# A hybrid decoder step on eight cores: small loads split, block 1 begun earlier, and the state-space history's inputs and tables set at the end of the attention, with token tiles in pairs

## The chip, the cores and the metric

The kernel runs on the 8 cores of one Trainium2 chip, each with its own share of the work and nothing exchanged between them. The metric is the device time in microseconds (us) of the slowest core. Lower is better. All traces here are of one profiled execution, on the slowest of its cores (core 2 before the change).

## What is computed

One layer of a decoder with three groups of heads side by side: a gated linear recurrence (RG-LRU) with a short convolution, a complex diagonal state-space model (S5), and a dilated window attention. It is evaluated for a prompt of 4096 tokens and for 8 samples of 8 tokens.

```python
hN = rms_norm(x, p['norm_g'])
z = hN @ p['w_in']
xa, ga, u, gb, q, k, v, gc = jnp.split(z, SPLITS, axis=-1)
xc, conv_new = causal_conv(xa, conv_buf, p['conv_w'], p['conv_b'])
ha, h_last = rg_lru(xc, h0, ...)
ya = ha * jax.nn.silu(ga)
yb, s_re, s_im = s5_ssm(u, s0_re, s0_im, ...)      # x_t = a * x_(t-1) + B u_t, y = C x + d u
...
yc = combine_dilations(outs).reshape(n, t, D_ATT) * jax.nn.silu(gc)
y = jnp.concatenate([rms_norm(ya, ...), rms_norm(yb, ...), rms_norm(yc, ...)], axis=-1)
x = x + y @ p['w_out']
```

Each core owns 512 of the 4096 prompt tokens (OWN) and one sample. It computes the projection of all 3584 tokens before its own (HIST, zero-padded on the left) as well, since recurrence, state and keys need them.

## The kernel before, in words

The program is four stages, one after the other, each a block in which every engine has its own list of instructions written out by hand; engines meet only on semaphores. Between stages all engines meet at a barrier (line 61).

**project** (0 to about 604 us). The tokens go through in 16 blocks b of 256 (TB), then the sample, then the own tokens again for the gates. float32 products are made of three reduced-precision ones, so inputs and weights are split into a high part (ScalarE: `x_high`, `weight_hi`) and a low part (GpSimd or VectorE: `x_low`, line 598 or 1040; `weight_lo`). For block b TensorE does three `channels(b, c)` (the recurrence's input, 24 products each), `gates(b - 1, c)` between them, then `tokens(v)` for its two tiles of 128 tokens, with `spread_rows(b + 1)` (line 795) after the first tile. `spread_rows` turns the RMS factors of the next block into a row; its result is copied by ScalarE in `copy_row`. `gates`, `spread_rows` and `turn` share one PSUM bank and go in turns (`take_turn`): each waits until the one before it was copied out. ScalarE does, per block, the gate functions and first taps, the next `x_high`, `squares(b + 2)`, `copy_row(b + 1)`, `rms_root(b + 2)` and the copies of the token tiles (`copy_out`, line 931). All loads are issued by SyncE in one list; `load_x(b)` waits until the block before was split (one buffer `x_raw`), `load_tokens(b)` until the squares of the block before are made. Eight small loads (identity, conv weights, vectors, gate weights, start flags, states, QK gains) count on one semaphore `ini`, on which TensorE waits before the tokens of block 0, ScalarE before the softplus of the recurrence's rate, and VectorE before it spreads the RMS factors. The token tiles' first 256 columns, u, are stored to the DRAM scratch `u_all`.

**attend** (about 609 to 693 us). Twelve tiles u, three dilation levels of four. TensorE scores tile u, turns the weights of tile u - 2 and multiplies them with v (`weigh`). GpSimd first makes the state weights (line 1356, 128x2048), then gathers the keys of tiles 4 to 11 (lines 1486, 1488); it has nothing after tile 11. SyncE loads v two tiles ahead (`load_v`), parts of the sample's cache, and stores each tile's output. Scratch buffer `kT` (keys) is read for the last time by the gather of tile 11.

**ssm** (693 to 824 us with its second part, `ssm_gate`). The state before the own tokens comes from the history: for each of 16 groups a table of powers (made by VectorE, lines 2005 to 2008, turned by TensorE, line 1823) is multiplied with the inputs u of 28 tiles of 128 tokens (`history(p)`, line 1847, for 8 pairs of groups), and VectorE weights the 28 results with the tile's factor and adds them (lines 2022, 2023, 2025). VectorE also makes `rr` (lines 1719 to 1722, `out_of_state`), GpSimd the rotations `cs` (line 1772) and its half of `rr`, and the sample's attention runs between (`scores`, `lows`, `exps`, `normalise`, `turn`, `spread`, `values`). A lower block-triangular matrix `dm` is put together by eight loads within SBUF (line 1751). After the last `history`, `into_state`, `into_frame`, `prompt_state`, `through` and `out` follow in a chain.

**project_out** (824 to 898 us): the joined and normalised outputs times `w_out`.

Of the kernel before, what the change touches and what calls it, by code (L numbers as in the profile page):

```python
# [23 lines left out]
P = 128  # L24
# [365 lines left out]
def project(nc, t, keep, early):  # L390
    with ExitStack() as ctx:
# [87 lines left out]
        gain_loaded, ini, set_up = f.sem("gain_loaded"), f.sem("ini"), f.sem("set_up")  # L479
# [7 lines left out]
        x0_hi, x0_lo = f.sem("x0_hi"), f.sem("x0_lo")  # L487
# [32 lines left out]
        def wait_split(eng, b):  # L520
# [3 lines left out]
            elif 1 <= b < POOL_LOWS:  # L524
                eng.wait_ge(split_pool, b)
# [80 lines left out]
        def _(sp):  # L606
# [23 lines left out]
            def store_z(v):  # L630
# [11 lines left out]
                sp.dma_start(t["u_all"][v * P:v * P + n, :], first).then_inc(z_stored[s], 16)  # L642
# [29 lines left out]
            load_tokens(0)  # L672
            load_x(1)
            sp.dma_start(keep["ident"][:], t["identity"]).then_inc(ini, 16)
            sp.dma_start(cw[:], t["conv_w"]).then_inc(ini, 16)
            sp.dma_start(vec[:], t["lru_vec"]).then_inc(ini, 16)
            sp.dma_start(wg[:], t["w_gates"]).then_inc(ini, 16)
            sp.dma_start(start[:], t["start"]).then_inc(ini, 16)
            sp.dma_start(xa_s[:, :, 0:CONV_W - 1], t["state_conv"]).then_inc(ini, 16)
            sp.dma_start(h_s[:], t["state_lru"]).then_inc(ini, 16)  # L680
            sp.dma_start(qk_gain[:], t["qk_gain"].rearrange("(o d) -> o d", o=1).broadcast_to([P, 2 * D_ATT])).then_inc(ini, 16)
            load_tokens(1)
            load_tokens(2)
# [4 lines left out]
            for b in range(OWN_S + 1):  # L688
# [16 lines left out]
                if b + 2 < HB:  # L705
                    load_x(b + 2)
# [32 lines left out]
        def _(pe):  # L739
# [23 lines left out]
            def gates(b, c):  # L763

                pe.wait_ge(conv_done, LT * b + c + 1)
# [23 lines left out]
            def spread_rows(b):  # L789

                pe.wait_ge(rs_spread, b + 1)
# [18 lines left out]
            for b in range(OWN_S + 1):  # L810
# [46 lines left out]
        def _(act):  # L857
# [102 lines left out]
            act.wait_ge(ini, 16 * 8)  # L960
            act.wait_ge(set_up, 2)

            act.activation(lam[:, 0], vec[:, 3], ACT.Abs).then_inc(lam_act, 1)
            act.wait_ge(lam_act, 1)
            act.activation(lam[:, 0], lam[:, 0], ACT.Exp, scale=-1.0).then_inc(lam_act, 1)
            act.wait_ge(lam_act, 2)
# [1981 lines left out]
```

## Time and profile before

| | us |
|---|---|
| median of 3 runs | 903.68 |
| the runs | 901.57, 903.68, 919.25 |
| the profiled execution | 899.84 |
| its span, core 2 | 898.1 |
| spans of the 8 cores | 891.7 to 898.1 |
| TensorE busy | 788.0 (88%) |
| VectorE busy | 542.5 (60%) |
| ScalarE busy | 454.7 (51%) |
| GpSimd busy | 268.1 (30%) |
| granted TensorE clock, mean | 0.933 |

The span is the time from the first to the last instruction of the slowest core; the profiled execution's own time is 1.7 us more. Engines are named PE (TensorE), DVE (VectorE), ACT (ScalarE), POOL (GpSimd), SP (SyncE) in the rows. A busy share over the whole span mixes four stages with different limits, so each stage is read by itself.

### The profile page before, as it was taken

What the parts mean: (1) busy time and instruction counts of PE and PEld (TensorE: products, weight loads), DVE (VectorE), ACT (ScalarE), POOL (GpSimd) and SP (SyncE); (2) the same over time, 40 slices, a digit from 0 to 9 for tenths busy, and PEclk for the clock granted to TensorE, in tenths of its full rate; (3) what the DMA queues carried; (4) which work ended last, traced back from release to release, by engine and by line L of the source; (5) the groups of instructions that cost most, each with busy time, mean ns of one, the idle gap of its engine ahead of it and who ended that gap; (6) DMA issues with size and microseconds to landing.
All of it is one profiled execution on the core that took longest, in us unless ns stands there. A gap on an engine that the chain in (4) does not pass through costs nothing. (4 is left out here: it accounts for less than half of the span.)

```text
span 898.1 us, 13522 instructions; the slowest of 8 cores (891.7 to 898.1 us)
## 1 busy us (share of the span) xinstructions
PE 788.0 (88%) x4989; PEld 648.0 (72%) x4989; DVE 542.5 (60%) x1079; ACT 454.7 (51%) x881; POOL 268.1 (30%) x444
## 2 busy tenths in 40 slices
PE   4589999999999999999999999948997398794897
PEld 4579988888888888888887587716874263673683
DVE  4257887564655745746737661366653689757854
ACT  5688888374473463562544642537652311066431
POOL 0222223700388888810000000038430952000300
PEclk9889999999999999999999999978988699796899
DMA  8546543312313304313062320057784701802232
GB/s 258 152 136 182 192 166 106 109 63 85 126 50 107 127 19 138 103 39 104 1 188 90 103 63 30 16 159 223 220 274 111 201 1 27 241 7 54 87 90 115
DMA packets 53454, 102.49 MB, mean 114 GB/s; under 512 B 10618, under 2 KB 39506, under 8 KB 50554
## 3 DMA queue, kind: packets, MB, share of 16 engines
q1 hardware_dynamic: 53388, 101.63, 36.8%
q8 instruction: 39, 0.64, 0.3%
q14 instruction: 27, 0.22, 0.1%
HBM read 81.39 MB, written 19.62 MB: 112 GB/s over the span
## 5 line engine op out<-in xcount | busy, mean ns | idle before, releaser
L781 PE MATMUL tok_ps<-w_hi,x_hi 128*128 128x512 f32 (+2 forms) x512 | 201.4, 393 | 9.2 <-DMA qk_gain<-in_qk_gain 6.9
L782 PE MATMUL tok_ps<-w_lo,x_hi 128*128 128x512 f32 (+2 forms) x512 | 195.1, 381 | 0.0
L783 PE MATMUL tok_ps<-w_hi,x_lo 128*128 128x512 f32 (+2 forms) x512 | 194.2, 379 | 0.0
L758 PE MATMUL ch_ps<-x_hi,w_hi 128*128 128x256 f32 (+1 forms) x432 | 130.8, 303 | 13.9 <-DVE w_lo L1031 11.4
L759 PE MATMUL ch_ps<-x_lo,w_hi 128*128 128x256 f32 (+1 forms) x432 | 123.6, 286 | 0.0
L760 PE MATMUL ch_ps<-x_hi,w_lo 128*128 128x256 f32 (+1 forms) x432 | 123.4, 286 | 0.0
L781 PEld LDWEIGHTS tok_ps<-w_hi,x_hi 128*128 128x128 f32 (+1 forms) x512 | 96.4, 188 | 30.8 <-issue 7.7
L931 ACT ACTIVATE z<-tok_ps,rs 128x1024 f32<-128x1024 f32 (+2 forms) x38 | 33.9, 908 | 159.1 <-PE tok_ps L783 126.0
L783 PEld LDWEIGHTS tok_ps<-w_hi,x_lo 128*128 128x128 f32 (+1 forms) x512 | 96.3, 188 | 21.9 <-issue 0.6
L782 PEld LDWEIGHTS tok_ps<-w_lo,x_hi 128*128 128x128 f32 (+1 forms) x512 | 96.7, 189 | 20.9 <-issue 0.6
L1079 DVE SCALAR_TENSOR_TENSOR xc<-yaT_xa,few,xc 128x256 f32<-128x256 f32 x144 | 81.1, 567 | 31.3 <-ACT xc L900 27.9
L758 PEld LDWEIGHTS ch_ps<-x_hi,w_hi 128*128 128x128 f32 x432 | 83.7, 194 | 15.6 <-DVE x_lo L1191 9.3
L759 PEld LDWEIGHTS ch_ps<-x_lo,w_hi 128*128 128x128 f32 x432 | 84.0, 194 | 0.8
L760 PEld LDWEIGHTS ch_ps<-x_hi,w_lo 128*128 128x128 f32 x432 | 83.5, 193 | 0.0
L1356 POOL TENSOR_TENSOR s_wv<-s_x,s_un 128x2048 f32<-128x2048 f32 x2 | 7.3, 3670 | 208.1 <-PE tok_ps L783 208.0
L768 PE MATMUL turns_ps<-xc,w_gates 128*128 128x256 f32 x192 | 51.6, 392 | 13.1 <-ACT qT_gates L908 11.5
L598 POOL TENSOR_TENSOR x_lo<-x_raw,x_hi 128x2048 fp32r<-128x2048 f32 x6 | 27.5, 4590 | 111.3 <-ACT x_hi L875 111.3
L1166 DVE COPY kT_stage<-turns_ps 128x384 f32<-128x384 f32 (+1 forms) x21 | 11.3, 537 | 69.1 <-PE turns_ps L807 69.0
L1072 DVE TENSOR_TENSOR yaT_xa<-ch_ps,rs_row 128x256 f32<-128x256 f32 x48 | 19.7, 419 | 52.1 <-PE ch_ps L760 52.1
L768 PEld LDWEIGHTS turns_ps<-xc,w_gates 128*128 128x128 f32 x192 | 33.3, 191 | 18.1 <-issue 12.9
L1629 ACT ACTIVATE p<-p,o 128x256 f32<-128x256 f32 (+1 forms) x72 | 33.7, 469 | 20.9 <-DVE o L1601 20.9
L907 ACT ACTIVATE qT_gates<-turns_ps,few 128x256 f32<-128x256 f32 (+1 forms) x51 | 23.2, 455 | 31.5 <-PE turns_ps L768 31.4
(374 smaller groups left out, 1613.6 us busy)
## 6 DMA issues: line engine op xcount, KB each, us to landing
x_tok<-in_x_tok SPq DMA_DIRECT2D x32, 512.0 KB, 5.3
x_raw<-in_xT SPq DMA_DIRECT2D x15, 1024.0 KB, 7.0
w_ring<-in_w_hist SPq DMA_DIRECT2D x11, 384.0 KB, 5.6
mid_u_all<-z SPq DMA_DIRECT2D x32, 128.0 KB, 2.1
s_cache<-in_w_out SPq DMA_DIRECT2D x8, 512.0 KB, 10.2
mid_v_all<-z SPq DMA_DIRECT2D x20, 192.0 KB, 2.2
mid_kT_all<-kT_stage SPq DMA_DIRECT2D x20, 192.0 KB, 2.8
v_tiles<-mid_v_all SPq DMA_DIRECT2D x20, 192.0 KB, 5.3
```

The lines of the kernel that those rows point to most:

```text
L598: nc.gpsimd.tensor_tensor(lo(b), x_raw[:], hi(b).bitcast(F32), ALU.subtract).then_inc(split_pool, 1)
L758: pe.matmul(out, w_hi[:, k, cols], xh[:, k, 0:n], start=(k == 0), stop=False)
L759: pe.matmul(out, w_hi[:, k, cols], xl[:, k, 0:n], start=False, stop=False)
L760: last = pe.matmul(out, w_lo[:, k, cols], xh[:, k, 0:n], start=False, stop=(k == KT - 1))
L768: last = pe.matmul(gate_ps[:, m, 0:width(b)], wg[:, m, c], conv_out(b, c), start=True, stop=True)
L781: pe.matmul(out, xh, w_hi[:, k, c0:c1], start=(k == 0), stop=False)
L782: pe.matmul(out, xh, w_lo[:, k, c0:c1], start=False, stop=False)
L783: last = pe.matmul(out, xl, w_hi[:, k, c0:c1], start=False, stop=(k == KT - 1))
L907: act.activation(r[:, c, 0:n], gate_ps[:, 0, 0:n], ACT.Tanh, scale=0.5, bias=vec[:, 1, c:c + 1]).then_inc(r_out, 1)
L931: act.activation(z[0:n, s, 0:cols], tok_ps[0:n, v % 2].rearrange("p g n -> p (g n)")[:, 0:cols], ACT.Copy, scale=rs[0:n, rs_col(v):rs_col( ...
L1079: op = v.scalar_tensor_tensor(conv_out(b, c), conv_in(b, c, k), cw[:, c, k:k + 1], conv_out(b, c), ALU.mult, ALU.add)
L1629: act.activation(rows, rows, ACT.Exp, scale=-1.0, bias=o[:, s, D_ATT + h:D_ATT + h + 1], accum_out=o[:, s, D_ATT + HEADS + h:D_ATT + HEADS ...
```

## The change

It does this, by stage:

- **Small loads.** `ini` is split into four semaphores: `ident_loaded` (identity; TensorE waits before `spread_rows(0)`), `small_loaded` (five small ones; ScalarE before its first taps, VectorE before its first convolution), `wg_loaded` (gate weights; TensorE before `gates(0, 0)`) and `qk_gain_loaded` (VectorE in block 5). Identity, conv weights and vectors are issued ahead of `load_x(1)`, the QK gains after `load_x(2)`.
- **Block 1.** The low part of block 1 moves from GpSimd to VectorE (`x_low(1)`, semaphore `x1_split`), straight after block 0's RMS factors; `load_x(2)` is issued in the prologue, before `load_tokens(2)`. VectorE copies block 0's channels before it waits for the squares of block 1. The softplus moves behind block 0's taps (ScalarE) and convolutions (VectorE).
- **History inputs.** u of the 28 history tiles is stored to a scratch `u_hist` of layout (partition, tile, column), and loaded at the end of the attention, in four parts of 896 KB: two ahead of v of tile 10, one behind it, one behind v of tile 11. They lie where `kT` was.
- **History tables.** GpSimd makes the powers table at the end of the attention, and with it a second one, of the tile before (`table_far`). Six small steps (128x256) come ahead of tile 9's keys, three steps of 128x2048 and twelve of 128x512 behind the keys of tile 11.
- **Paired tiles.** `history(p)` multiplies even tiles with `table_far` and odd ones with the table and adds both in PSUM: 4 products of 224 columns in place of 2 of 448, and VectorE weights and adds 14 results in place of 28. Both tables are turned at the beginning of ssm, 8 turns a round, ScalarE copying one half and VectorE the other.
- **Order in ssm.** The history comes first; the turns of the weights, `out_of_state`, and the sample's steps are placed between pairs. GpSimd's last step waits for the last `history` product in place of the `dm` loads; ScalarE waits for these before it squares ya.

```diff
-            for b in range(1, POOL_LOWS):
+            for b in range(2, POOL_LOWS):
...
-                sp.dma_start(t["u_all"][v * P:v * P + n, :], first).then_inc(z_stored[s], 16)
+                u_out = t["u_hist"][:, v] if v < HT else t["u_all"][v * P - HIST:v * P - HIST + n, :]
+                sp.dma_start(u_out, first).then_inc(z_stored[s], 16)
...
             load_tokens(0)
+            sp.dma_start(keep["ident"][:], t["identity"]).then_inc(ident_loaded, 16)
+            sp.dma_start(cw[:], t["conv_w"]).then_inc(small_loaded, 16)
+            sp.dma_start(vec[:], t["lru_vec"]).then_inc(small_loaded, 16)
             load_x(1)
...
             load_tokens(1)
+            load_x(2)
+            sp.dma_start(qk_gain[:], ...).then_inc(qk_gain_loaded, 16)
             load_tokens(2)
...
-                    pe.wait_ge(set_up, 2)
-                    pe.wait_ge(ini, 16 * 8)
...
             rms_mean(0)
-            v.wait_ge(ini, 16 * 8)
             v.wait_ge(set_up, 2)
...
             rms_spread(0)
+            x_low(1)
...
+                if b == 0:
+                    for c in range(LT):
+                        copy_channel(b, c)
+                    rms_mean(1)
+                    rms_spread(1)
+                    v.wait_ge(small_loaded, 16 * 5)
+                    convolve(b, 0)
+                    convolve(b, 1)
...
+def history_tables(nc, pool, keep, hist, down_w, tabled):
...
+    tt(near, part(down_c[:, 0], "c", every), part(down_b[:, 0], "b", every), ALU.mult)
+    tt(far, part(down_c[:, 1], "c", every), part(down_b[:, 1], "b", every), ALU.mult)
+    tt(near, near, far, ALU.add)
+    for g in range(0, GROUPS, n):
+        gs = slice(g, g + n)
+        tt(far[:, gs], part(down_c[:, 0], "c", gs), part(down_w[:, 0], "b", gs), ALU.mult)
+        tt(temp, part(down_c[:, 1], "c", gs), part(down_w[:, 1], "b", gs), ALU.mult)
+        tt(far[:, gs], far[:, gs], temp, ALU.add)
...
+                if tile is not None and tile.u == len(TILES) - 2:
+                    sp.wait_ge(k_copied, len(TILES) - len(TILES) // 3)
+                    load_history(sp, t, hist, 0, 2)
                 if tile is not None and tile.u >= SLOTS:
                     sp.wait_ge(pv_done, tile.u - SLOTS + 1)
                     load_v(sp, t, early, tile)
+                if tile is not None and tile.u == len(TILES) - 2:
+                    load_history(sp, t, hist, 2, 3)
+                if tile is not None and tile.u == len(TILES) - 1:
+                    load_history(sp, t, hist, 3, 4)
...
                 for n in range(2):
                     g = 2 * p + n
-                    last = pe.matmul(pair_ps[p % 2][:, n, 0:HT * GC], table[:, g], uh[:, :, g * GC:(g + 1) * GC], start=True, stop=True)
+                    out, u = pair_ps[p % 2][:, n, 0:HM * GC], uh[:, :, g * GC:(g + 1) * GC].rearrange("p (m x) e -> p x m e", x=2)
+                    pe.matmul(out, table_far[:, g], u[:, 0], start=True, stop=False)
+                    last = pe.matmul(out, table[:, g], u[:, 1], start=False, stop=True)
...
+            turn_tables(0)
+            turn_tables(1)
+            pe.wait_ge(hist["uh_loaded"], 64)
+            history(0)
+            turn_tables(2)
+            history(1)
+            turn_tables(3)
+            sample.scores(pe, 0)
+            history(2)
+            sample.scores(pe, 1)
...
+            history(5)
...
             sample.turn(pe)
+            history(6)
             sample.values(pe)
             pe.matmul(s1_ps[:, 0:GROUPS], turn_i[:], x0..., start=True, stop=True).then_inc(xi_done, 1)
             history(7)
...
+            copy_far(0)
+            copy_far(1)
             history(0)
+            copy_far(2)
+            history(1)
+            copy_far(3)
             sample.lows(v, 0)
+            v.wait_ge(sample.q_masked, PAIRS)
+            out_of_state(v, v, 0, keep["qT_gates"], RR_RE, rr_re, ALU.add)
             sample.lows(v, 1)
+            history(2)
+            history(3)
             sample.lows(v, 2)
+            history(4)
             sample.normalise(v)
+            history(5)
             sample.spread(v)
-            for p in range(4, HPAIRS):
+            for p in range(6, HPAIRS):
                 history(p)
```

## Rows read from the trace of the kernel before

**Rows 1.** Windows by stage: start:end, length, busy (count) per engine, clock, DMA share, GB/s.

```profile
0.00:65.00 65.00, 39.82 (x238) 37.74 (x239) 25.45 (x62) 43.26 (x75) 9.53 (x8) 0.89 0.61 181
65.00:604.00 539.00, 516.48 (x2944) 440.66 (x2942) 328.30 (x610) 296.94 (x513) 172.79 (x382) 0.98 0.30 98
604.00:693.00 89.00, 72.96 (x1009) 59.20 (x1009) 46.55 (x194) 47.76 (x173) 37.78 (x21) 0.88 0.72 215
693.00:800.00 107.00, 82.07 (x486) 57.48 (x487) 83.25 (x95) 26.42 (x42) 39.82 (x30) 0.83 0.38 102
```

**Rows 2.** Timeline of TensorE in blocks 0 and 1: start, us, instruction, [idle before, releaser].

```profile
31.16 0.55 PE L781 MATMUL tok_ps<-w_hi,x_hi 128*128 128x256 f32 x1 [6.95 <-DMA qk_gain<-in_qk_gain]
...
42.16 0.36 PE L758 MATMUL ch_ps<-x_hi,w_hi 128*128 128x256 f32 x1 [2.37 <-DVE yaT_xa L1072]
...
64.80 0.61 PE L795 MATMUL turns_ps<-ident,rs_wide 128*128 128x128 f32 x4
```

**Rows 3.** Timeline of ScalarE in the same stretch.

```profile
24.63 1.89 ACT L875 ACTIVATE x_hi<-x_raw 128x2048 fp32r<-128x2048 f32 x1
...
37.26 1.05 ACT L881 ACTIVATE x_tok<-x_tok 128x1024 f32<-128x1024 f32 x1
...
56.69 1.91 ACT L875 ACTIVATE x_hi<-x_raw 128x2048 fp32r<-128x2048 f32 x1 [2.89 <-DMA x_raw<-in_xT]
```

**Rows 4.** Timeline of SyncE's issues: the tokens of blocks 1 and 2.

```profile
22.20 17.60 SPq L628 DMA_DIRECT2D x_tok<-in_x_tok  x4
```

**Rows 5.** DMA issues up to 80 us: count, KB each, median us to landing.

```profile
x_tok<-in_x_tok SPq DMA_DIRECT2D x10, 512.0 KB, 6.6
```

**Rows 6.** Timeline of GpSimd in the attention and in ssm.

```profile
614.03 3.68 POOL L1356 TENSOR_TENSOR s_wv<-s_x,s_un 128x2048 f32<-128x2048 f32 x1
...
658.91 3.70 POOL L1486 COPY k_tiles<-kT 128x640 f32<-128x640 f32 x3 [1.37 <-PE s_ps L1511]
...
704.76 1.76 POOL L1772 TENSOR_TENSOR s_uT<-s_cs,s_turns 128x256 f32<-128x256 f32 x1
...
711.37 0.69 POOL L1772 TENSOR_TENSOR s_cs<-s_cs,s_uT 128x256 f32<-128x256 f32 x1
...
714.41 1.18 POOL L1772 TENSOR_TENSOR s_cs<-s_cs,s_uT 128x512 f32<-128x512 f32 x1
```

**Rows 7.** Timelines of SyncE and TensorE at the attention's end.

```profile
677.94 13.70 SPq L1466 DMA_DIRECT2D mid_o_all<-o  x12
...
684.90 0.32 PE L1546 MATMUL o_ps<-v_tiles,pT 128*32 128x64 f32 x8 [1.80 <-DMA v_tiles<-mid_v_all]
```

**Rows 8.** Windows of 3 us at the attention's end, columns as in rows 1.

```profile
672.00:675.00 3.00, 3.00 (x84) 1.79 (x68) 1.78 (x11) 0.80 (x4) 0.00 (x0) 0.58 1.02 364
```

**Rows 9.** Timeline of TensorE in ssm.

```profile
716.45 6.16 PE L1847 MATMUL s_pair<-s_uh,s_table_h 128*128 128x448 f32 x8 [13.37 <-DMA s_uh<-mid_u_all]
...
751.94 8.59 PE L2363 MATMUL s_s<-s_cache,s_place 128*48 128x384 f32 x26 [0.84 <-DVE s_place L2410]
...
770.77 7.09 PE L1858 MATMUL s_pair<-s_uT,s_wv 128*128 128x65 f32 x32 [6.04 <-DVE s_chunked L2023]
...
782.51 3.68 PE L1858 MATMUL s_pair<-s_uT,s_wv 128*128 128x65 f32 x32
```

**Rows 10.** VectorE in ssm: two groups by form (busy, mean ns, idle), then its timeline.

```profile
L2025 DVE TENSOR_REDUCE s_chunked<-s_chunked 128x64 f32<-128x1792 f32 x8 | 25.3, 3166 | 0.3
L2022 DVE TENSOR_TENSOR s_chunked<-s_pair,s_turns 128x896 f32<-128x896 f32 x8 | 8.6, 1080 | 10.0 <-PE s_pair L1847 9.8
...
700.56 1.80 DVE L1719 TENSOR_TENSOR s_rr<-s_bc,s_pw 128x1280 f32<-128x1280 f32 x1
...
709.26 1.53 DVE L1722 TENSOR_TENSOR s_rr<-s_rr,s_lags_z 128x1024 f32<-128x1024 f32 x1
...
773.82 0.17 DVE L2042 COPY s_x0i<-s_s 128x16 f32<-128x16 f32 x1
```

**Rows 11.** Timeline of SyncE in ssm: the loads that put `dm` together.

```profile
744.82 6.79 SPq L1751 DMA_DIRECT2D s_u_dm<-s_lags_z  x8
```

More of the change, by code:

```diff
@@ new lines, in history_tables, with tt, part @@
+def history_tables(nc, pool, keep, hist, down_w, tabled):
+    steps = [0]
+    def tt(out, a, b, op):
+        if steps[0]:
+            pool.wait_ge(tabled, steps[0])
+        nc.gpsimd.tensor_tensor(out, a, b, op).then_inc(tabled, 1)
+        steps[0] += 1
+    down_c, down_b = keep["tables"]["down_c"], keep["tables"]["down_b"]
+    near, far = tokens_down(hist["table_h"]), tokens_down(hist["lags_z"])
+    n = PICK // P
+    temp = hist["turn_pick"][:].rearrange("p (g b c) -> p g b c", g=n, b=TBL)
+    def part(x, of, gs):
+        count = gs.stop - gs.start
+        if of == "c":
+            return x[:, gs].rearrange("p g (o c) -> p g o c", o=1).broadcast_to([P, count, TBL, CH])
+        return x[:, gs].rearrange("p g (b o) -> p g b o", o=1).broadcast_to([P, count, TBL, CH])
+    every = slice(0, GROUPS)
+    tt(near, part(down_c[:, 0], "c", every), part(down_b[:, 0], "b", every), ALU.mult)
[6 more added lines that the diff above has]
+        tt(far[:, gs], far[:, gs], temp, ALU.add)
@@ L1479, in _ @@
                 s = tile.u % SLOTS
+                if tile.u == len(TILES) - 3:
+                    table_of_tile_before(nc, pool, keep, down_w, shift, shifted)
                 if tile.u >= len(TILES) // 3 + SLOTS:
@@ L1634, in _, with ssm @@
             visits(visit)
-STAGE_LHS, STAGE_TABLE, STAGE_U, STAGE_LAG = 0, 8, 12, 16
-STAGES = 20
+STAGE_LHS, STAGE_U, STAGE_LAG = 0, 8, 12
+STAGES = 16
 FOUR = 4
 HPAIRS = GROUPS // 2
-def ssm(nc, t, keep, late):
+HM = HT // 2
+def ssm(nc, t, keep, late, hist):
     with ExitStack() as ctx:
@@ L1819, in turn_weights, with turn_tables @@
                 return last
-            def turn_table(out, k):
-                for n in range(FOUR):
-                    last = pe.transpose(out[:, n * P:(n + 1) * P], table[:, (k - STAGE_TABLE) * FOUR + n], keep["ident"][:])
-                return last
+            def turn_tables(b):
+                if b:
+                    pe.wait_ge(near_out, b)
+                    pe.wait_ge(far_out, b)
+                for x, (of, done) in enumerate(((table, near_done), (table_far, far_done))):
+                    for n in range(FOUR):
+                        last = pe.transpose(stage_ps[:, x, n * P:(n + 1) * P], of[:, b * FOUR + n], keep["ident"][:])
+                    last.then_inc(done, 1)
             def turn_u(out, k):
@@ L2771, in program @@
             late["o_stored"] = [late[f"o_stored{j}"] for j in range(UNROLL)]
-            attend(nc, t, keep, late, early)
-        ssm(nc, t, keep, late)
+            hist = history_places(nc)
+            hist["uh_loaded"] = stay.sem("uh_loaded")
+            attend(nc, t, keep, late, early, hist)
+        ssm(nc, t, keep, late, hist)
         project_out(nc, t, keep, late)
```

226 lines of the change are left out of this document (127 added, 99 removed).

## The prediction

> **What bounds the kernel now.** I read the stages first, each by itself [rows 1]. Up to 65 us TensorE is busy for only 39.8, while the DMA engines are 61% busy: the start waits for loads. From 65 to 604 TensorE is busy 516 of 539 us: whatever is gained before 65 is handed on to the end of this stage, nothing in it is worth much by itself. In the attention (604 to 693) no engine is full, and the DMA engines are busiest (0.72). In ssm (693 to 800) VectorE is busy 83 of 107 us and TensorE 82, at a mean clock of 0.83.
>
> Then the waits of each weak stage. At the start TensorE stands 6.95 us for the QK gains, the last of the eight small loads [rows 2], although the product that it starts then needs none of them; ScalarE stands 2.89 us for x of block 2 in the middle of the gate functions on which TensorE waits [rows 3]. In ssm TensorE stands 13.37 us for the history inputs, starts `history` at 716.45 and at half clock, and VectorE's last `history` step ends where line 2042 starts, at 773.82 [rows 9, 10]. From about 719.8 (716.45, half of the 6.16 us of the first two pairs, and the latency) to there VectorE has practically no gap: it is the bound, and its 25.3 us of reductions (8 of 3.17) and two times 8.6 of products are the bulk [rows 10].
>
> **Start (small loads, block 1).** TensorE's last product of block 0's channels ends 6.95 us before 31.16, at 24.2. Nothing holds the tokens then: they need the u weights' split and block 0, both done. I follow the new chain. Tokens 0, the row of RMS factors, tokens 1 and the first channels of block 1 take TensorE from 24.2 to about 33 (before, the channels began at 42.16 [rows 2]). ScalarE splits block 1 from 24.63 [rows 3], so VectorE's low part (GpSimd's moved to it, about 2.4 us by 1.08 for 896 columns [rows 10]) is out at about 29, ahead of need, and x of block 2 is issued at 29 and there by about 36: the 2.89 us wait goes. What is late next is the tokens' squares. Block 1's tokens are issued at 22.2, as before [rows 4], and land, after 6.6 us and a busy queue [rows 5], near 30; two squares of 1.05 [rows 3] end at 32.2; only then are block 2's tokens issued, they land 6.6 later at 38.9, their squares end at 41.2, the row copy at 41.6. `gates(0, 0)` waits for this copy through `take_turn`, and behind it on TensorE are the other channels of block 1. So TensorE gets a new wait of about 6.5 us before these gates and 1.5 before `spread_rows(1)`, in place of 6.95, 2.37 and, later, 2.89. From there both engines run as before: root, two copies, a table load, gate functions from 45.4, no wait for x, second `spread_rows` of the stage's block 1 at about 54.7. It was at 64.80 [rows 2]. That is 10.1 us, and the plain sum of the two load waits is 9.8. I take **10 us off**; ends: 7 (only the first wait goes, ScalarE eats the rest) and 12 (the 2.37 goes too). The three small loads now ahead of x of block 1 can move its landing by a microsecond; ScalarE took it without any wait at 24.63, so part of that is covered. The softplus and the QK gains' scaling are a few instructions of 0.2 to 0.4 us beside waits; nil. The store of u to another layout has the same 128 rows of 1 KB; nil.
>
> **Attention.** GpSimd: six steps of 128x256 ahead of tile 9's keys. One costs 0.69 alone and 1.76 beside VectorE's two-input work [rows 6], so 4 to 11 us; GpSimd idles ahead of each of the last gathers (1.37 us before tile 11's [rows 6]), and SLOTS lets it run a tile ahead of the scores: nil to 1 us for TensorE, and tile 11's keys end at about 664 in place of 662.6 [rows 6]. Behind them three steps of 128x2048 at 3.7 to 4.5 and twelve of 128x512 at 1.1 to 1.2 [rows 6]: 12 + 14 = 26 us, ending at about 690. The stage ends today with SyncE's stores at 691.6 [rows 7]: just covered, and the first thing uncovered if they are slower. DMA: 1.8 MB go ahead of v of tile 10, 0.9 behind it. The queues are full up to 675, at 364 GB/s [rows 8], so these 2.7 MB take 7.4 us more, to 682.4; v of tile 11 (1 MB, 2.7 us, issued at 677) then lands at 686 to 688, and TensorE starts on it at 684.90 today [rows 7]; v of tile 10 costs about 1 us and is inside this. I take **2.5 us on**, between 0 and 10 (all 3.67 MB at that rate).
>
> **ssm.** Times from the stage's start (693 today [rows 1]). Two rounds of table turns and copies, then `history(0)` on TensorE at half clock: VectorE starts on pair 0 at about 7.5, where today it starts at 26.8. One pair costs VectorE 1.08 + 1.08 + 3.17 = 5.3 us today [rows 10]; with half the elements the two products are 0.55 to 0.6 and the reduction 1.66: 2.75, eight of them 22. Into the chain come `out_of_state`, hidden today in the load wait from 700.56 to 710.8 (six instructions [rows 10], 10.3 us), and two copies behind pair 0 (0.65 each, by the 1.08 for 896 columns). The sample's steps stay: 80.8 - 26.8 - 8 x 5.3 = 11.6 us. Together 7.5 + 22 + 10.3 + 1.3 + 11.6 = 52.7. New waits: TensorE's product of pair 7 is queued behind the sample's `values` (8.59 us, [rows 9]), these behind `spread`, and `normalise` behind ScalarE's copies; I get pair 7 out of TensorE at +59, VectorE done at +62. So 9 us of VectorE's saving turn into these waits, and 80.8 - 62 = 19 us remain. Then the clock: today TensorE idles 6.04 us before `into_state`, and two of them take 7.09 us against 3.68 for the same later at full clock [rows 9]; it will have been busy right before, so 2.5 of these 3.4 us are won. The powers table (VectorE's work up to 700.56 today) was in the shadow of the load wait: nothing for its removal by itself. Sixteen more turns are inside the 7.5.
>
> Cover needed here: `dm` must be loaded before `into_frame(0)` at +62.8. GpSimd's half of `rr` starts when the turns of u are done, which I put at +36 (TensorE's list up to there, step by step at the durations of rows 9), its zeroing ends at +51, the eight loads take 6.8 us to issue [rows 11] and land by +59. That leaves 4 us. GpSimd's rotations must be ready by +33, else they push the same chain: they start at about +7 to +10 and take some 12 us alone, with part of them beside `out_of_state`.
>
> Here a rule bears: by the Trainium skill ("SBUF — State Buffer", Who interferes with whom) a VectorE instruction with two SBUF inputs and a GpSimd instruction that reads SBUF exclude each other, the later one blocks whole. This trace agrees, 0.69 against 1.76 us for the same step [rows 6]. By the rule as by the row the steps beside `out_of_state` end with it, at +28, and the sum is the same.
>
> So ssm gives **21.5 us off**; ends: 12 (`dm` or the rotations late by 9) and 26 (the waits around `values` half as long). The 24 us of `ssm_gate` and the output projection have their loads earlier than needed and keep their times.
>
> **Sum.** -10 + 2.5 - 21.5 = -29. The profiled execution has 899.84, its span 898.1, and would become 871; the median of the runs is 903.68, 3.8 above the profiled one, and would become **874**.
>
> **Rivals.**
> - *GpSimd's tables end the attention (slower).* If the 26 us stretch as the small step did beside VectorE, by 1.76/0.69 = 2.55, they take 66 and end at 730, 38 later than the stores: -10 + 38 - 21.5 = +6.5, 910 us. It decides from a factor of about 2.1 on. For it: the stretch is in the trace [rows 6]. Against: VectorE's work in the attention reads scores and turned weights from PSUM, and GpSimd's 128x2048 steps beside the same work took 3.68 [rows 6]. By the skill's rule above there is no lock with one SBUF input. 3%.
> - *The history loads hold up v.* v of tiles 10 and 11 come behind everything and the stores behind that: +8, and 2 more for the first loads of ssm: -21.5, 882 us. For it: queues full [rows 8], TensorE already waits for v [rows 7]. Against: from 604 to 693 the queues are 0.72 busy [rows 1], with most of the free part at the end. 15%.
> - *Another chain in ssm.* `dm` or the rotations come 8 to 10 us later than I have them: 882 us. For it: 4 us of slack only. Against: what starts them lies before VectorE's bulk, not behind it. 15%.
> - *ScalarE keeps the start.* The new wait before `gates(0, 0)` is longer, 5 us gained: 879 us. 12%.
> - *It does only half:* the pairs cost VectorE more than half, or TensorE's waits eat them, and the end gives 8: 888 us. 7%.
>
> **How the numbers follow.** Forecast 48%, the rivals as above. What a measurement can tell from no change is 2%, 18 us, a limit of 885.6. Faster than that: the forecast, most of three rivals: 0.86. Within 2%: 0.11. Slower: the table rival stretched further, 0.03. The range 863 to 888 takes the good ends (-12, 0, -26 give 866, with some room for the medians) and all the rivals but the first.
>
> **What would show it.** Right: TensorE's gap before the first tokens gone and a gap of 6 us before the first gates; the second row spreading of block 1 near 55; the barrier before ssm 7 to 8 us earlier on the clock of the run; first history product of ssm near +5; reductions of 1.7 us; line of the state's start copies near +62; `into_state` at 1.8 each. Wrong: GpSimd the last at the attention's end; v of tile 11 later than 3 us; VectorE waiting for the `dm` loads before `into_frame`; or TensorE gaps of 2 us and more in the blocks after 65 us, which would give the start's gain back.

## The result and the profile after

Median of 4 runs after the change: 891.96 us (890.11 to 953.71), beside 908.88 for 4 runs of the kernel before in the same session (901.57 to 919.25). The ratio is 0.9849, 95% interval 0.9807 to 0.9891: 1.5% faster, less than the 2% that the prediction took as what can be told from no change, though the interval lies below 1. Forecast were 874 us (about 3.3%) and a range of 863 to 888. The kernel before stands 5 us higher here than in the three runs that the forecast started from, but this is not the miss: 0.9849 of 903.68 is 890, outside the range as well. Comparisons leave disturbed executions out, of the changed kernel the one of 953.71, and of the profile of no_start below the disturbed half of the cores (0 to 3). The profiled execution took 892.9, its span is 891.1 on core 5 (877.7 to 891.1 over the eight cores).

Before and after are profiled on different slowest cores (2 and 5), and the cores differ by up to 13 us. So I set the same six events side by side on all eight cores and took means:

| us, mean of 8 cores | before | after | difference | forecast |
|---|---|---|---|---|
| second `spread_rows` of block 1's stage, at | 61.7 | 57.6 | -4.1 | -10 |
| first score of the attention, at | 607.6 | 604.9 | -2.7 | -10 |
| attention, up to ssm's first instruction | 83.7 | 89.7 | +6.0 | +2.5 |
| ssm, up to the copy for the state's start | 79.5 | 66.2 | -13.3 | -19 |
| from there to ssm's last copy (`xe`) | 24.7 | 21.9 | -2.8 | -2.5 |
| gate and output, up to the end of VectorE's last instruction | 95.9 | 95.7 | -0.2 | 0 |
| end of VectorE's last instruction | 891.4 | 878.4 | -13.0 | -29 |

The spans end 3.9 us behind that last instruction in both; their means are 895.3 and 882.3, 13 us apart as well.

Windows by stage on core 5 (start:end, length, busy and count of PE, PEld, DVE, ACT, POOL, clock, DMA share, GB/s), answering to [rows 1]:

```profile
0.00:65.00 65.00, 43.09 (x293) 41.41 (x294) 35.32 (x75) 46.24 (x82) 5.22 (x7) 0.89 0.73 202
604.00:700.00 96.00, 79.93 (x1008) 63.02 (x1008) 46.87 (x192) 47.53 (x173) 67.14 (x41) 0.78 0.82 239
700.00:793.00 93.00, 81.38 (x535) 64.87 (x536) 64.65 (x96) 26.41 (x42) 36.40 (x30) 0.88 0.33 78
```

VectorE's work in ssm fell from 83.25 to 64.65 us, and the chain to the start copy is 13.3 us shorter. The attention's clock fell from 0.88 to 0.78, its DMA share rose from 0.72 to 0.82.

The start on core 5, TensorE, ScalarE and SyncE by time, answering to [rows 2 to 4]:

```profile
44.17 2.05 PE L776 MATMUL turns_ps<-xc,w_gates 128*128 128x256 f32 x4 [10.52 <-ACT rs_row L900]
...
57.94 0.61 PE L805 MATMUL turns_ps<-ident,rs_wide 128*128 128x128 f32 x4
```
```profile
40.28 1.06 ACT L889 ACTIVATE x_tok<-x_tok 128x1024 f32<-128x1024 f32 x1 [4.34 <-DMA x_tok<-in_x_tok]
...
42.61 1.06 ACT L889 ACTIVATE x_tok<-x_tok 128x1024 f32<-128x1024 f32 x1 [1.18 <-DMA x_tok<-in_x_tok]
```
```profile
29.67 0.33 SPq L625 DMA_DIRECT2D x_raw<-in_xT  x1
30.04 0.43 SPq L688 DMA_DIRECT2D qk_gain<-in_qk_gain  x1
30.51 1.25 SPq L632 DMA_DIRECT2D x_tok<-in_x_tok  x2
```

The wait before the first tokens is gone. The new one, before the first gates, is 10.5 us (9.0 to 12.4 over the cores) and not 6.5: the tokens of block 2 were issued at 30.5, even earlier than the forecast 32.2, but had 1 MB of x and the QK gains right ahead of them and came 10 and 12 us later, not 6.6 [rows 5]. And the wait that went was 6.95 on core 2 [rows 2], but on the eight cores of the same execution 7.29, 6.40, 6.95, 4.38, 2.72, 2.43, 3.64 and 5.07.

The attention's end on core 5, GpSimd, SyncE and TensorE, answering to [rows 6, 7]; then the loads of v for tile 10 with their size and the time from issue to landing, on core 5 after and on core 2 before; then windows of 10 us on core 5:

```profile
661.36 3.72 POOL L1435 TENSOR_TENSOR s_table_h<-s_un,s_turns 128x2048 f32<-128x2048 f32 x1
...
686.74 1.26 POOL L1435 TENSOR_TENSOR s_lags_z<-s_lags_z,s_turn_pick 128x512 f32<-128x512 f32 x1
```
```profile
663.88 1.29 SPq L1462 DMA_DIRECT2D s_uh<-mid_u_hist  x2
667.51 0.32 SPq L1470 DMA_DIRECT2D v_tiles<-mid_v_all  x1
...
668.50 0.44 SPq L1462 DMA_DIRECT2D s_uh<-mid_u_hist  x1
...
677.59 0.34 SPq L1470 DMA_DIRECT2D v_tiles<-mid_v_all  x1
```
```profile
684.98 0.44 PE L1657 MATMUL o_ps<-v_tiles,pT 128*32 128x64 f32 x8 [3.71 <-DMA v_tiles<-mid_v_all]
```
```profile
v_tiles<-mid_v_all SPq DMA_DIRECT2D x1, 768.0 KB, 13.2
v_tiles<-mid_v_all SPq DMA_DIRECT2D x1, 192.0 KB, 17.1
```
```profile
v_tiles<-mid_v_all SPq DMA_DIRECT2D x1, 768.0 KB, 6.0
v_tiles<-mid_v_all SPq DMA_DIRECT2D x1, 192.0 KB, 7.1
```
```profile
655.00:665.00 10.00, 8.09 (x167) 6.89 (x167) 5.47 (x22) 5.69 (x23) 9.07 (x6) 1.00 0.98 286
665.00:675.00 10.00, 8.40 (x187) 5.39 (x188) 3.73 (x18) 2.96 (x13) 9.69 (x5) 0.80 1.00 308
675.00:685.00 10.00, 5.48 (x72) 3.28 (x70) 3.71 (x18) 2.96 (x13) 9.38 (x9) 0.50 1.00 308
```

GpSimd's tables take 26.6 us and end at 688.0, before SyncE's last stores (698.96). The product with v that starts at 684.98 is tile 10's; its v was issued behind two loads of 896 KB and took 10 us longer to land than before. TensorE waits for it 3.8 us in the mean of the cores (2.7 to 5.9). In the window of 675 to 685 the queues are full and TensorE, idle for 4.5 of 10 us, was granted 0.50, the 1.2 GHz level, where the two windows ahead of it have 1.00 and 0.80.

ssm on core 5, VectorE (a group by form, then by time), GpSimd and TensorE, answering to [rows 9, 10]:

```profile
L2143 DVE TENSOR_REDUCE s_chunked<-s_chunked 128x64 f32<-128x896 f32 x8 | 13.4, 1674 | 0.3
L2518 DVE TENSOR_SCALAR s_place<-s_place 16x408 f32<-16x408 f32 x3 | 9.4, 3184 | 0.0
...
738.33 9.41 DVE L2518 TENSOR_SCALAR s_place<-s_place 16x408 f32<-16x408 f32 x3
747.77 0.17 DVE L2523 TENSOR_TENSOR s_place<-s_place 16x24 f32<-16x24 f32 x1
...
763.85 0.62 DVE L2140 TENSOR_TENSOR s_chunked<-s_pair,s_turns 128x448 f32<-128x448 f32 x1 [8.67 <-PE s_pair L1967]
...
766.62 0.16 DVE L2168 COPY s_x0i<-s_s 128x16 f32<-128x16 f32 x1
```
```profile
737.10 3.86 POOL L1832 TENSOR_TENSOR s_u_dm<-s_bc,s_pw 128x2048 f32<-128x2048 f32 x1
741.04 4.51 POOL L1834 TENSOR_TENSOR s_rr<-s_rr,s_u_dm 128x2048 f32<-128x2048 f32 x1
745.61 1.91 POOL L1910 MEMSET s_u_dm<- 128x2048 f32 x1
```
```profile
747.79 1.14 PE L2473 MATMUL s_s<-ident,s_place 16*128 16x16 f32 x9 [5.73 <-DVE s_place L2518]
...
752.23 8.88 PE L2489 MATMUL s_s<-s_cache,s_place 128*48 128x384 f32 x26
```

A pair costs VectorE 0.62 + 0.61 + 1.67 = 2.9 us (2.75 forecast). What I had not computed is `normalise`: three multiplications of 16x408 take 9.41 us together, the same on all eight cores (9.39 to 9.41). The group's mean of 3184 ns hides how: the first ends 0.2 us behind GpSimd's first product shown, the second 0.2 us behind the next, the third 0.2 us behind the fill. TensorE waits for them, and everything of the sample behind it is late. Before the change the same three took 3.82 to 3.85 on the eight cores, beside GpSimd's last product and its fill; on core 2, VectorE and GpSimd:

```profile
741.51 3.83 DVE L2392 TENSOR_SCALAR s_place<-s_place 16x408 f32<-16x408 f32 x3
```
```profile
738.28 4.53 POOL L1722 TENSOR_TENSOR s_rr<-s_rr,s_u_dm 128x2048 f32<-128x2048 f32 x1
742.87 1.92 POOL L1801 MEMSET s_u_dm<- 128x2048 f32 x1
```

### The profile page after: what moved, and what is told of

It reads as the page before. It is cut to its first block and busy times, and to the rows that moved or that the text cites. A ratio compares the mean times of both kernels' runs of the same rounds, so it can differ in the third digit from the quotient of the medians.

```text
span 891.1 us, 13653 instructions; the slowest of 8 cores (877.7 to 891.1 us)
## 1 busy us (share of the span) xinstructions
PE 791.1 (89%) x5037; PEld 656.9 (74%) x5037; DVE 528.6 (59%) x1081; ACT 452.4 (51%) x879; POOL 289.6 (33%) x464
## 5 line engine op out<-in xcount | busy, mean ns | idle before, releaser
L1089 DVE SCALAR_TENSOR_TENSOR xc<-yaT_xa,few,xc 128x256 f32<-128x256 f32 x144 | 83.0, 580 | 27.4 <-ACT xc L908 22.6
L776 PE MATMUL turns_ps<-xc,w_gates 128*128 128x256 f32 x192 | 52.7, 398 | 19.6 <-ACT rs_row L900 10.5
L602 POOL TENSOR_TENSOR x_lo<-x_raw,x_hi 128x2048 fp32r<-128x2048 f32 x5 | 23.2, 4640 | 109.0 <-ACT x_hi L883 109.0
L776 PEld LDWEIGHTS turns_ps<-xc,w_gates 128*128 128x128 f32 x192 | 34.3, 197 | 24.4 <-issue 20.0
L1740 ACT ACTIVATE p<-p,o 128x256 f32<-128x256 f32 (+1 forms) x72 | 33.7, 470 | 24.7 <-DVE o L1712 24.7
```

The source lines that it names most:

```text
L602: nc.gpsimd.tensor_tensor(lo(b), x_raw[:], hi(b).bitcast(F32), ALU.subtract).then_inc(split_pool, 1)
L776: last = pe.matmul(gate_ps[:, m, 0:width(b)], wg[:, m, c], conv_out(b, c), start=True, stop=True)
L1089: op = v.scalar_tensor_tensor(conv_out(b, c), conv_in(b, c, k), cw[:, c, k:k + 1], conv_out(b, c), ALU.mult, ALU.add)
L1740: act.activation(rows, rows, ACT.Exp, scale=-1.0, bias=o[:, s, D_ATT + h:D_ATT + h + 1], accum_out=o[:, s, D_ATT + HEADS + h:D_ATT + HEADS ...
```

## The experiments

All 12 in one table, each read as the means above (no_start over cores 4 to 7). Ratios are to the kernel before, over the runs of the same session. The last two lengths together give ssm up to its last copy.

| kernel | row spreading at | first score at | attention | ssm to start copy | to last copy | ratio, 95% interval |
|---|---|---|---|---|---|---|
| before | 61.7 | 607.6 | 83.7 | 79.5 | 24.7 | |
| after | 57.6 | 604.9 | 89.7 | 66.2 | 21.9 | 0.9849, 0.9807 to 0.9891 |
| start_only | 57.1 | 602.5 | 84.1 | 80.5 | 24.7 | 0.9939, 0.9906 to 0.9971 |
| no_start | 61.6 | 609.8 | 89.6 | 66.2 | 21.9 | 0.9898, 0.9868 to 0.9927 |
| tokens_first | 52.8 | 600.9 | 90.3 | 66.5 | 21.9 | 0.9769, 0.9709 to 0.9828 |
| no_tables | 58.3 | 606.8 | 90.4 | 66.3 | 21.9 | 0.9863, 0.9807 to 0.9919 |
| hist_last | 57.3 | 603.1 | 87.4 | 68.3 | 24.0 | 0.9837, 0.9782 to 0.9891 |
| hist_mid | 56.2 | 602.8 | 86.7 | 66.2 | 21.5 | 0.9812, 0.9791 to 0.9832 |
| scale_on_act | 57.7 | 606.3 | 91.9 | 59.0 | 23.6 | 0.9781, 0.9739 to 0.9823 |
| im_after_scale | 56.6 | 603.3 | 90.3 | 62.0 | 22.8 | 0.9773, 0.9750 to 0.9796 |
| pair7_first | 57.1 | 603.4 | 89.9 | 63.5 | 24.1 | 0.9826, 0.9778 to 0.9873 |
| three | 51.9 | 596.9 | 90.4 | 56.1 | 22.9 | 0.9644, 0.9622 to 0.9667 |
| four | 52.2 | 597.3 | 87.4 | 56.2 | 23.7 | 0.9639, 0.9589 to 0.9688 |
| best | 52.6 | 601.5 | 87.8 | 55.8 | 25.9 | 0.9680, 0.9648 to 0.9712 |

Kernels whose start is the same agree at the first score within 602.5 to 606.8, so one profile's first score is good to about 2 us; lengths inside ssm repeat within 0.3.

**start_only** and **no_start**: the diff's projection part (loads, block 1, softplus) alone on the kernel before, and undone in the changed one.

> The kernel before with the projection part of the change alone (loads split, block 1 split early by VectorE, softplus later); attention and ssm as they were. The theory that the forecast stands on: block 1's row spreading 10 us earlier and all of it handed on, 10 us off, ratio 0.989. The theory from the two traces: the profiled core of before, core 2, stood 6.95 us for the QK gains, but core 5 only 2.43, and over the eight cores that row spreading moved from 61.7 to 57.6 us and the first score of the attention from 607.7 to 605.0, so the start is worth 2.5 to 4 us, ratio 0.995 to 0.997.

> The changed kernel with the projection part undone (loads and block 1 as before), the history inputs, tables and paired tiles kept. If the parts add, this has what the start does not: over the cores 6 us on in the attention, 13.3 off up to the state's start copies, 2.7 off behind them, so 10 us off, ratio 0.988 to 0.990. If the forecast's start was worth 10 us and something else ate it, this one is only 3 us off, ratio 0.997. In the trace: first score near 607.7, the state's start copies 66 us behind the start of ssm, the attention again 6 us longer than before.

The parts add: 0.9939 x 0.9898 = 0.9838 against 0.9849. The eight kernels with the new start have a mean first score of 604.1, the two with the old one 608.7: the start is worth 4.6 us by the profiles and 5.5 by the ratio of start_only, half of the 10 forecast, though more than the 2.5 to 4 that I then expected from the two traces. ssm is 66.2 with either start.

**tokens_first**:

```diff
             load_tokens(1)
+            load_tokens(2)
             load_x(2)
             sp.dma_start(qk_gain[:], ...).then_inc(qk_gain_loaded, 16)
-            load_tokens(2)
```

> The changed kernel with the tokens of block 2 issued ahead of x of block 2 and of the QK gains. In the changed kernel ScalarE stood 4.34 and 1.18 us for these tokens, which came 10 us behind their issue with 1 MB of x ahead of them, and TensorE 9.5 to 10.5 us before the first gates. Theory, that these tokens are what is late: gates and the second row spreading come 2.5 to 3.5 us earlier, TensorE's wait is 6.5 to 7.5 us; at the first score 1.5 to 3 us of it are left, ratio 0.982 to 0.984. Rival: the tokens are issued no earlier, since they wait for ScalarE's squares of block 1, and the queue's latency is the same whatever is ahead, so under 1 us.

On core 5, TensorE and ScalarE:

```profile
39.03 2.04 PE L776 MATMUL turns_ps<-xc,w_gates 128*128 128x256 f32 x4 [5.37 <-ACT rs_row L900]
```
```profile
36.44 1.04 ACT L889 ACTIVATE x_tok<-x_tok 128x1024 f32<-128x1024 f32 x1
...
37.48 1.04 ACT L889 ACTIVATE x_tok<-x_tok 128x1024 f32<-128x1024 f32 x1
```

The wait halves (4.7 to 5.6 over the cores), the row spreading comes 4.8 us earlier, more than expected, and the ratio is 0.8% under the changed kernel's. The four kernels with this order have a mean first score of 599.2, 4.9 under the eight with the changed order, so what is won at the start is kept. The tokens were what was late, through what lay ahead of them in the queue.

**no_tables**: two fills with zero in place of `history_tables`' 15 steps; it leaves the history's share of the state out of its result.

> The changed kernel without GpSimd's history tables: in the place of the 15 products and sums there are two fills with zero, so the history's part of the state is left out of the result. Everything behind runs as before on these zeros. Theory, that the 26.7 us of tables lie beside other work and cost the attention nothing: the stage from first score to start of ssm stays at 89.6 within 1 us. Rival, that GpSimd beside VectorE and ScalarE slows them (the products were 3.72 us, unstretched, so this is not likely) or keeps the barrier waiting: the stage is 3 to 6 us shorter.

90.4 us against 89.7 with the tables: they cost the attention nothing. That rival is out.

**hist_last** and **hist_mid**: the history loads behind v of tile 11, all four, or three with one between v of tile 10 and 11.

```diff
                 if tile is not None and tile.u == len(TILES) - 2:
                     sp.wait_ge(k_copied, len(TILES) - len(TILES) // 3)
-                    load_history(sp, t, hist, 0, 2)
                 if tile is not None and tile.u >= SLOTS:
                     ...load_v(sp, t, early, tile)
                 if tile is not None and tile.u == len(TILES) - 2:
-                    load_history(sp, t, hist, 2, 3)
+                    load_history(sp, t, hist, 0, 1)
                 if tile is not None and tile.u == len(TILES) - 1:
-                    load_history(sp, t, hist, 3, 4)
+                    load_history(sp, t, hist, 1, 4)
```

> The changed kernel with all four loads of history inputs issued behind v of the last tile of the attention, where two stood ahead of v of tile 10 and one between the two. Theory, that the attention's 6 us come from v of tiles 10 and 11 standing behind the 2.7 MB: TensorE's waits for v (3.9 us on core 2, 5.6 on core 5) fall to 1 to 2 and the stage from the first score to the start of ssm is 3 to 5 us shorter than the changed kernel's 89.6; the history inputs land some 10 us later, before history(0) needs them, ratio 0.980. Rival, that the attention's end is set by something else (GpSimd's tables, the stores of o): the waits for v fall, the stage stays at 88 to 90. Second rival: the loads now collide with the stores of o and the stage ends as late, or ssm waits for them.

> The changed kernel with one load of history inputs between v of tile 10 and v of tile 11, and three behind v of tile 11. With all four behind, tile 10 came out 3.7 us earlier against the first score and tile 11 3.1, but ssm took 2.1 us more (68.3 against 66.2 us to the state's start copies), its own loads being queued behind the history. Theory, that each load of 0.9 MB costs 2.5 us to whatever stands behind it: tile 10 as with all four behind (76.4), tile 11 at 83.6 to 85, and ssm 1 us over the changed kernel's; in all 1 to 3 us under the changed one (ratio 0.981 to 0.983). Rival: no difference to all four behind, ratio 0.984.

When the output of tiles 9, 10 and 11 was copied out, in us from the first score, mean of 8 cores: before 69.5, 74.9, 80.7; after 68.9, 80.1, 86.7; no_tables 69.5, 80.8, 87.1; hist_last 70.6, 76.4, 83.6; hist_mid 69.5, 76.5, 83.4. The change's attention is as before up to tile 9 and loses 5.2 us at tile 10, whose v has 1.8 MB ahead of it: at the 364 GB/s of [rows 8] that is 4.9 us. (The Trainium skill, "SBUF — State Buffer", section Can I just issue two DMAs to hit both halves?, says that all DMAs of a kernel run on the same 16 engines and serialise; the trace agrees, with the share of 1.00 and v landing 10 us later behind the history loads.) Moving the loads gives 3.6 to 3.7 of the 5.2 us back, about TensorE's mean wait of 3.8; what makes the other 1.5 us isn't shown. With all four behind, the start copies come 2.1 us later in ssm. ScalarE's wait for u at ssm's start grew from 1.0 to 2.1 in the mean, up to 5.0 on one core, and the stretch behind the copies grew by 2.1 too, with TensorE's clock low in it on seven of eight cores. The ratio of hist_last, 0.9837 where 0.980 was expected, shows no gain over the change. With one load between, ssm loses nothing. The attention is still 3.0 to 3.7 us longer than before in both, half of the 6; that half is open.

**scale_on_act**: the multiplications on ScalarE.

```diff
-        for x in range(PAIRS):
-            m = dve.tensor_scalar(w[:, x], w[:, x], self.den[:, x:x + 1], None, ALU.mult)
-        m.then_inc(self.scaled, 1)
...
+    def scale(self, act):
+        act.wait_ge(self.den_inv, 1)
+        for x in range(PAIRS):
+            m = act.activation(self.w[:, x], self.w[:, x], ACT.Copy, scale=self.den[:, x:x + 1])
+        m.then_inc(self.scaled, 1)
```

> The changed kernel with the three multiplications of the sample's normalisation (16x408 each) moved from VectorE to ScalarE, behind its first copy of the lags. In the changed kernel these took VectorE 9.41 us on core 5 beside GpSimd's two products of its half of rr (3.86 and 4.51 us), where they took 3.83 before. Theory, that the two engines shut each other out of SBUF in these forms: on ScalarE they cost about 0.6 us each and end with VectorE free, the state's start copies come 4 to 6 us earlier, and the kernel is 4 to 5 us under the changed one (ratio to the kernel before 0.980). Rival, that GpSimd's traffic slows every reader of SBUF: ScalarE's three take 3 us each too and nothing is gained. Second rival, that the chain then waits for the dm loads or for TensorE's products of the sample: the copies come earlier by 1 to 2 us only.

On core 0, ScalarE, VectorE and GpSimd:

```profile
740.44 1.69 ACT L2504 ACTIVATE s_place<-s_place 16x408 f32<-16x408 f32 x3 [1.14 <-DVE s_place L2523]
```
```profile
742.23 0.85 DVE L2528 TENSOR_TENSOR s_place<-s_place 16x24 f32<-16x24 f32 x1 [1.82 <-ACT s_place L2504]
743.12 0.17 DVE L2530 TENSOR_TENSOR s_place<-s_place 16x24 f32<-16x24 f32 x1
...
744.39 1.71 DVE L2145 TENSOR_REDUCE s_chunked<-s_chunked 128x64 f32<-128x896 f32 x1
```
```profile
739.18 3.86 POOL L1832 TENSOR_TENSOR s_u_dm<-s_bc,s_pw 128x2048 f32<-128x2048 f32 x1
743.12 4.60 POOL L1834 TENSOR_TENSOR s_rr<-s_rr,s_u_dm 128x2048 f32<-128x2048 f32 x1
```

ScalarE's three take 1.69 us beside the same GpSimd products. A sum of 16x24 on VectorE, both inputs in SBUF, takes 0.85, up to where GpSimd's product ends (743.04), and the next 0.17. A reduction beside the next product takes 1.71, as elsewhere. The start copy comes 7.2 us earlier, more than the 4 to 6 expected; 1.7 us of it are lost again behind the copy, where TensorE's clock was low on six of eight cores and not on two.

**im_after_scale**: the same work on the same engines, without the overlap.

```diff
             pool.wait_ge(stage_done, STAGE_LAG)
+            pool.wait_ge(sample.scaled, 1)
             out_of_state(nc.gpsimd, pool, 1, u_dm, RR_IM, rr_im, ALU.subtract)
```

> The changed kernel with one wait more: GpSimd begins its half of rr only when VectorE has finished the three multiplications of the normalisation, which stay on VectorE. The work is the same, only the overlap goes. Theory, that the 9.4 us were exclusion by GpSimd's products: the three fall back to 3 to 4 us together (1.3 each, as before the change, or less). GpSimd's half then begins some 9 us later, its zeroing, the dm loads and their landing with it, and VectorE waits for dm before its first step into the frame: the gain of 6 us is lost there, and more, so the state's start copies come 5 us earlier, the last copy of ssm 2 to 5 us later, and the kernel is as fast as the changed one or up to 5 us slower (ratio 0.984 to 0.990). Rival, that the multiplications are slow for another reason (their reads of a place that a DMA or ScalarE fills): they stay at 9 us.

On core 2, VectorE and GpSimd:

```profile
733.40 1.10 DVE L2519 TENSOR_SCALAR s_place<-s_place 16x408 f32<-16x408 f32 x3
...
734.75 3.83 DVE L2526 TENSOR_TENSOR s_place<-s_place 16x24 f32<-16x24 f32 x1
```
```profile
734.68 3.86 POOL L1831 TENSOR_TENSOR s_rr<-s_bc,s_pw 128x2048 f32<-128x2048 f32 x1 [11.36 <-DVE s_place L2519]
```

Alone, the three take 1.10 us. The exclusion is shown twice over: it moved to the next instruction with two inputs in SBUF, 0.17 us of work held for 3.83. The second half of the expectation missed: the dm loads were still there in time, the start copy comes 4.2 us earlier, and one added wait made the kernel faster, 0.9773.

**pair7_first**: `history(7)` ahead of `sample.values` on TensorE.

```diff
             history(6)
+            history(7)
             sample.values(pe)
             pe.matmul(s1_ps[:, 0:GROUPS], ...).then_inc(xi_done, 1)
-            history(7)
```

> The changed kernel with one move in TensorE's list: the history product of pair 7 ahead of the sample's values, not behind them. In the changed kernel VectorE stood 8.67 us for that product behind 8.9 us of values. Theory, that this wait is part of the 9 us by which the state's start copies miss: VectorE ends its last pair beside values, the copies follow the values directly, 3 to 4 us earlier, ratio 0.981. Rival, that values itself comes as late and into_state is queued behind it: the wait goes from VectorE, but the first into_state moves by less than 1.5 us and so does the end, ratio 0.984.

The copy comes 2.7 us earlier, but the stretch behind it is 1.4 longer on every core (22.5 or 25.8 us against 21.1 or 24.4, by TensorE's clock). That leaves 1.3 us, and `into_state` itself starts 1.3 us earlier in ssm: the rival was right, it hung on `values` anyway, and the ratios can't show the rest.

**three** and **four**: tokens_first, scale_on_act and pair7_first together; then hist_mid too.

> The changed kernel with three edits of the earlier runs together: tokens of block 2 first, the normalisation's multiplications on ScalarE, pair 7 ahead of values. Alone they gave 4 us at the first score (604.9 to 600.9), 7.2 us and 2.8 us at the state's start copies. If they add, the start copies come 14 us earlier, with TensorE's clock behind them taking back up to 3: 10 to 13 us under the changed kernel, ratio 0.972. Rival, that behind ssm's copies the dm loads are then late (with the multiplications on ScalarE they were seen by ScalarE 3.1 us ahead of the first step into the frame): pair 7's move gives nothing more, 8 to 10 us, ratio 0.975.

> The last kernel and the order of history loads of the one before it (one between v of tile 10 and of tile 11, three behind). If that order is worth 1 to 3 us in the attention less 1 in ssm: ratio 0.970 to 0.972, the best of all. Rival: with ssm's chain shorter by 10 us the later landing of u and of the history inputs is on its path, and the ratio is 0.973 to 0.975, no better than with the three edits.

The three give more than expected, 0.9644. In ssm they add as they did alone: the start copy at 56.1 us, 10.1 earlier, for 7.2 and 2.7. The surplus stands at the first score, 8.0 us earlier where tokens_first gave 4.0, and two profiles can't say more of it than their 2 us each. The fourth gives 3.0 us in the attention by the profiles; in the ratios it can't be seen (0.9639). The median of the kernel four is 870.35 us against 905.36 for the kernel before in its session, the lowest here, though not to be told from three.

**best** (so named before it ran): as four, but the multiplications on VectorE and GpSimd waiting for the whole normalisation (`pool.wait_ge(sample.new_step, 2)`).

> The kernel of four edits, but the exclusion is taken away by order and not by engine: the multiplications stay on VectorE, and GpSimd's half of rr waits until the whole normalisation is done (its last sum too, which took 3.83 us beside GpSimd's first product when GpSimd waited for the multiplications alone). Undisturbed the three took 1.10 us, the two sums about 0.2 each, so VectorE is done with it 3.5 us sooner than with ScalarE's (4.0 us from the reciprocal to the first sum's end there). Theory, that VectorE's chain is what counts: the state's start copies come at 53 to 55 us from ssm's start (56.2 before this edit), ratio 0.960 to 0.963. Rival, that the dm loads, now begun later, are waited for: the copies come earlier, the last copy of ssm does not, ratio 0.964 to 0.967. Second rival, that TensorE's values products fall to half clock (10.8 us in the run with the wait, 8.9 in the changed kernel): 2 us of it are lost, ratio 0.963 to 0.965.

On core 3, VectorE, then TensorE:

```profile
743.09 0.17 DVE L2167 COPY s_x0i<-s_s 128x16 f32<-128x16 f32 x1 [5.27 <-PE s_s L2039]
...
751.13 0.42 DVE L2182 TENSOR_TENSOR s_lags_z<-s_pair,s_cs 128x256 f32<-128x256 f32 x1 [7.25 <-DMA s_u_dm<-qT_gates]
```
```profile
751.24 2.51 PE L1997 MATMUL s_stage<-s_u_dm,s_uT 128*65 128x128 f32 x16 [2.79 <-DMA s_u_dm<-qT_gates]
753.55 6.93 PE L1977 MATMUL s_pair<-s_uT,s_wv 128*128 128x65 f32 x32
```

0.9680, above each of the three ranges expected (0.960 to 0.967). Its interval overlaps that of four, so against four a gain isn't there and a loss isn't shown. VectorE is through with the history early and waits 5.27 us for TensorE before the start copy, which so comes at 55.8 and not at 53 to 55, and then 7.25 us for dm (6.0 to 7.3 over the cores, none in four). TensorE waits too, and on core 3 alone it comes out at the 1.2 GHz level (6.93 us for what takes 3.68 on the other seven and in [rows 9]). ssm up to its last copy takes 81.7 us against 79.9 in four. That is the first rival: once the chain is short, GpSimd's half of rr, the fill and the dm loads are waited for. It isn't all of the difference: the first score stands 4.2 us behind four's with the same start, and gate and output took 2.2 us longer, which no run explains.

## Why the prediction was wrong

Much of the mechanism was right: every wait that should go went, the pair cost, the start of VectorE's first pair (7.8 us from ssm's start against 7.5), GpSimd's 26.6 us under cover, the untouched stages. Three terms were mis-sized, all in the same direction, and the experiments name each.

- **Start: -10 forecast, -2.7 by the two profiles, 4.6 to 5.5 by the runs.** The failed step: "I take 10 us off", held up by the plain sum of two waits, 6.95 and 2.89. The 6.95 us are those of the slowest core, where the mean of the eight is 4.9; and block 2's tokens were to land 6.6 us behind their issue by a median over all token loads [rows 5], with 1 MB of x just put ahead of them by the change itself. That mis-sized the new wait by 4 us, and tokens_first gives 4.8 back by putting them first. The 2 and the 4 make up the 5.9 by which the row spreading fell short of 10.
- **Attention: +2.5 forecast, +6.0 measured.** The failed step: "v of tile 10 costs about 1 us and is inside this". I counted the bytes against the end of the queue, not against the next load that somebody waits for. With 1.8 MB ahead of it tile 10's v landed 17.1 us behind its issue and not 7.1, TensorE waited 3.8 us for it in the mean, and the tile came out 5.2 us later; 3.7 of this came back when the loads were moved, the rest stays open.
- **ssm: -19 up to the start copies forecast, -13.3 measured.** The failed step: "The sample's steps stay". I took `normalise` over at 3.83 us, without asking what lay beside it, though I had put GpSimd's half of rr at +36 to +51 and so over its place. That half and the fill behind it, steps that the change only moves, now stood over all three multiplications: 9.41 us in place of 3.83, which is 5.6 of the 5.7 missing. Taking the three off VectorE gives 7.2 us. I had the rule in hand and applied it to two-input instructions alone; "no lock with one SBUF input", among the rivals, fits VectorE's work on PSUM there, beside which GpSimd's table product took 3.72 us, and not these multiplications. The Trainium skill ("SBUF — State Buffer", Who interferes with whom) says that a `tensor_scalar` too can run in a mode that needs the ports it shares with GpSimd, and that it then excludes every GpSimd instruction for its whole length, while an instruction with two SBUF inputs excludes only those that read. The runs agree: 9.41 beside three GpSimd instructions, one of them a fill that reads nothing, and 1.10 alone.

Behind the copies -2.5 was forecast for the clock and -2.8 came, but as a mean of two kinds, and so partly by luck: on six cores `into_state` fell from 7.09 to 3.79 us and the stretch took 21.1, on two it took 4.8 and 5.8 and the stretch 24.4. The dm slack of 4 us held in the changed kernel, and best shows where it ends.

Of the rivals, *The history loads hold up v* and *ScalarE keeps the start* both came true in part, and *Another chain in ssm* in size though by another cause. Each had been priced as the only thing to go wrong; the three misses together are 16 us, which the range, built from one at a time, didn't reach.

## What to carry to other kernels

Read a stall on all cores before you price it, and count the bytes of a moved load against the next load that someone waits for. When instructions slide against each other, list which short VectorE ones come to lie beside long GpSimd ones: of the forms seen here, a multiplication by a column within SBUF and a sum of two SBUF inputs, each can wait for the end of a whole GpSimd instruction, however short it is itself, while a reduction was not held. And where three rivals are independent, the range has to hold their sum.

## What the runs showed of the hardware that I had not expected

Three VectorE multiplications of 16x408, 1.10 us in all, took 9.41 beside GpSimd's two products and a fill, and 3.83 beside a product and a fill; ScalarE's took 1.69 in the same company. On some cores TensorE went through the same products behind the history at half clock and on others not: in scale_on_act, `into_state` took 5.19 us on core 0 and 3.79 on core 1, after the same wait of 1.25 us, which makes the stretch to the last copy 24.4 or 21.1 us. What decides between the two isn't shown.

```profile
759.65 5.19 PE L1978 MATMUL s_pair<-s_uT,s_wv 128*128 128x65 f32 x32 [1.25 <-DVE s_chunked L2143]
```
```profile
761.36 3.79 PE L1978 MATMUL s_pair<-s_uT,s_wv 128*128 128x65 f32 x32 [1.25 <-DVE s_chunked L2143]
```
